# Attention scores and latent values of a hybrid decoder trunk: which halves of the tensor array two products use

**Trace summary.** The page is one execution under the profiler, slowest core; times in us unless marked ns, Lnnn a source line. Parts: engine busy times, 40 slices in busy tenths (PEclk is TensorE's granted clock), DMA queues, the critical chain, the costliest instruction groups (busy, mean ns, idle before and its releaser), DMA issues.

```text
span 752.8 us, 11701 instructions
## 1 busy us (share of the span) xinstructions
PE 728.3 (97%) x4960; PEld 557.7 (74%) x4960; DVE 411.5 (55%) x572; ACT 271.5 (36%) x371; POOL 164.4 (22%) x109
## 2 busy tenths in 40 slices
PE   8999999999999899999999999999999999999994
PEld 6998999999998643444489999989999876344441
DVE  4677456665465723443575745756554855253345
ACT  3565544545433111111247355455353420111122
POOL 2984694000020010000000448900000101000000
PEclk9999999999999999999999999999999999999997
DMA  8736675334398889999426467543436897899941
GB/s 330 298 116 209 192 252 179 113 116 150 127 389 304 354 298 387 421 421 420 162 73 251 149 205 236 200 159 113 148 132 244 315 406 293 306 421 419 422 191 57
DMA packets 30670, 187.78 MB, mean 249 GB/s; under 512 B 4052, under 2 KB 4632, under 8 KB 10008
## 3 DMA queue, kind: packets, MB, share of 16 engines
q1 hardware_dynamic: 24768, 173.03, 59.9%
q10 hardware_dynamic: 4120, 7.68, 3.1%
q0 software_dynamic: 1728, 6.29, 2.3%
HBM read 180.36 MB, written 3.15 MB: 244 GB/s over the span
## 4 chain that ended last, share of the span: by engine, by line
PE 82%; DVE 8%; POOL 5%; ACT 2%; DMA 2%; issue 1%; DVEq 0%; POOLq 0%; SPq 0%; ACTq 0%
PE ps L1754 15%; PE ps L1360 14%; PE ps L1362 13%; PE ps L1361 13%; PE ps L1795 8%; PE ps L1590 3%; DVE w_lo L863 2%; PE ps L1476 2%; PE ps L1810 2%; PE ps L1775 2%; PE ps L1811 2%; PE ps L1599 1%; POOL full_turns L780 1%; PE ps L1725 1%; POOL tables L781 1%; DMA pos_i<-positions 1%
## 5 line engine op out<-in xcount | busy, mean ns | idle before, releaser
L863 DVE TENSOR_TENSOR w_lo<-raw,w_hi 128x2048 fp32r<-128x2048 f32 x68 | 154.9, 2284 | 75.9 <-ACT w_hi L486 75.5
L1360 PE MATMUL ps<-hT_hi,w_lo 128*128 128x256 f32 x640 | 184.4, 288 | 0.0
L1361 PE MATMUL ps<-hT_lo,w_hi 128*128 128x256 f32 x640 | 181.0, 283 | 0.0
L1362 PE MATMUL ps<-hT_hi,w_hi 128*128 128x256 f32 x640 | 181.0, 283 | 0.0
L486 ACT ACTIVATE w_hi<-raw 128x2048 fp32r<-128x2048 f32 x68 | 121.0, 1785 | 165.2 <-PE ps L1362 153.4
L1360 PEld LDWEIGHTS ps<-hT_hi,w_lo 128*128 128x128 f32 x640 | 122.1, 191 | 3.5 <-issue 3.1
L1361 PEld LDWEIGHTS ps<-hT_lo,w_hi 128*128 128x128 f32 x640 | 122.2, 191 | 0.2
L1362 PEld LDWEIGHTS ps<-hT_hi,w_hi 128*128 128x128 f32 x640 | 122.2, 191 | 0.0
L1754 PE MATMUL ps<-ring,xg 128*64 128x512 f32 x512 | 112.7, 593 | 0.0
L1754 PEld LDWEIGHTS ps<-ring,xg 128*64 128x64 f32 x512 | 36.4, 137 | 71.1 <-issue 70.8
L1259 DVE TENSOR_TENSOR xt<-xt,ps 128x512 f32<-128x512 f32 x64 | 39.7, 681 | 78.0 <-PE ps L1811 77.5
(11 more groups left out here) (263 smaller groups left out, 1258.0 us busy)
## 6 DMA issues: line engine op xcount, KB each, us to landing
ring<-moe_weights SPq DMA_DIRECT2D x96, 1024.0 KB, 12.8
raw<-mix_weights SPq DMA_DIRECT2D x64, 1024.0 KB, 5.0
x_rows<-xt ACTq DMA_DIRECT2D x4, 512.0 KB
raw<-mix_weights SPq DMA_DIRECT2D x4, 384.0 KB, 4.6
cst<-constants ACTq DMA_DIRECT2D x1, 1083.0 KB, 5.9
xt<-x SPq DMA_DIRECT2D x2, 512.0 KB, 4.6
raw<-mix_weights SPq DMA_DIRECT2D x2, 512.0 KB, 9.9
out<-hn SPq DMA_DIRECT2D x2, 512.0 KB, 2.7
```

The source lines that it names most:

```text
L863: dve.tensor_tensor(lo[:, 0:width], raw[:, u % RAW_SLOTS, 0:width], hi[:, 0:width].bitcast(F32), ALU.subtract).then_inc(split_lo, 1)
L1360: pe.matmul(out_, lhs[1], rhs[0], start=start, stop=False, **kw)
L1361: pe.matmul(out_, lhs[0], rhs[1], start=False, stop=False, **kw)
L1362: return pe.matmul(out_, lhs[0], rhs[0], start=False, stop=stop, **kw)
```

**Timings so far.**

| what | value |
|---|---|
| time, median of 3 runs | 760.52 us (755.87 to 761.03) |
| the profiled execution | 754.65 us, span 752.8 us, granted clock 0.993 |
| TensorE busy | 728.3 us, 97% of the span |
| VectorE, ScalarE, GpSimd busy | 55%, 36%, 22% |
| the chain that ended last | TensorE 82%, VectorE 8%, GpSimd 5%, ScalarE 2%, DMA 2% |
| the stretch 109 to 157 us (gates 0 to 5, layer 0) | TensorE 47.77 of 48.00 us, VectorE 29.66, ScalarE 25.68 |
| the stretch 157 to 181 us | TensorE 23.70 of 24.00 us, VectorE 14.33, ScalarE 10.16 |
| VectorE mask operation, 128x384 and 128x768 (line 1023) | 556 and 959 ns at the shortest and longest, x16 |
| VectorE mask operation of a pair job, 128x768 (line 1016) | 957 ns, x4 |

**Computes.**

```python
def mla_attention(...):                       # 4 heads, causal
    sc = (jnp.einsum('bqhd,bkhd->bhqk', qn, k_nope) + jnp.einsum('bqhd,bkd->bhqk', qr, k_rope)) * scale
    p = jax.nn.softmax(jnp.where(causal, sc, NEG), axis=-1)
    return jnp.einsum('bhqk,bkhd->bqhd', p, v)

DIL_CONFIGS = ((128, 1), (512, 4), (2048, 16))    # three sets of window and dilation
for gi, (window, dilation) in enumerate(DIL_CONFIGS):
    qg = apply_rope(dil[:, :, gi, 0], pos)
    kg = apply_rope(dil[:, :, gi, 1], pos)
    o_g, lse_g = dilated_group_attention(qg, kg, dil[:, :, gi, 2], window, dilation)
alpha = jax.nn.softmax(jnp.stack(lses, axis=0), axis=0)
o_c = jnp.sum(alpha[..., None] * jnp.stack(outs, axis=0), axis=0)

branches = jnp.stack([o_a, o_b, o_c], axis=2)
merged = jnp.sum(sigmoid(gate_logits) * einsum('bsnc,ncd->bsnd', branches, w_branch), axis=2)
```

**Patch.** The columns of the weights of the second set's queries and keys (`d1q`, `d1k`) are laid with the two heads of each pair swapped, so head h of set 1 lies in the other row half. The scores of a `dil` job go in the order set 0, set 1, set 2, the outputs of sets 0 and 2 to one bank and that of set 1 to the other; mask and values follow the order 0, 2, 1. In a `pair` job the heads of set 1 land in the other bank, and the one mask operation of VectorE becomes four smaller ones. The values of two `mla` heads are multiplied together, after the second of them, with the heads alternating between the column halves; both heads' transposes are kept in `pT` (three blocks each).

```diff
-WITH_VALUES = [j for j, (kind, h, _) in enumerate(JOBS) if kind != "dil" or h % 2 == 1]
+WITH_VALUES = [j for j, (kind, h, _) in enumerate(JOBS) if kind == "pair" or h % 2 == 1]
+
+DIL_ORDER = (0, 2, 1)
...
-            return pT2 if JOBS[j][0] == "dil" and JOBS[j][1] % 2 else pT
+            if JOBS[j][0] == "mla":
+                return pT[:, 3 * (JOBS[j][1] % 2):3 * (JOBS[j][1] % 2) + 3, :]
+            return (pT2 if JOBS[j][0] == "dil" and JOBS[j][1] % 2 else pT)[:, :, :]
...
-                return [(0, 512 * e + 128 * g, 128, (g, e)) for g in range(3) for e in range(2)]
-            w = 128 * (b + 1)
-            return [(b, g * w, w, g) for g in range(3)]
+
+                return [(0, 512 * i + 128 * g, 128, (g, (i + (g == 1)) % 2)) for g in range(3) for i in range(2)]
+
+            return [(b, DIL_ORDER.index(g) * SEQ, SEQ, g) for g in range(3)]
...
-                    if j == 0:
+                    if j < 2:
                         act.wait_ge(roped, layer * len(ROTATIONS) + 7)
...
-                        mask = const("dil_mask0").unsqueeze(1).broadcast_to([P, 2, 384])
-                        chain(dve.scalar_tensor_tensor(out=by_head, in0=ps[:, 4:6, 0:384], scalar=HEAD ** -0.5, in1=mask,
-                                                       op0=ALU.mult, op1=ALU.add))
+                        for e in range(2):
+                            for lo, bank_ in ((0, 4 + e), (1, 5 - e)):
+                                outer = lambda a: a.rearrange("p (g n) -> p g n", g=3)[:, lo::2, :]
+                                ins = dve.scalar_tensor_tensor(out=outer(by_head[:, e, :]), in0=outer(ps[:, bank_, 0:384]),
+                                                               scalar=HEAD ** -0.5, in1=outer(const("dil_mask0")),
+                                                               op0=ALU.mult, op1=ALU.add)
+                        chain(ins)
...
-                            q_, k_ = dq[g][half(h), h // 2, qs], dk[g][half(h), h // 2, 0:n]
+
+                            q_, k_ = dq[g][half(h + (g == 1)), h // 2, qs], dk[g][half(h + (g == 1)), h // 2, 0:n]
...
-                    if j in (0, HEADS):
-                        pe.wait_ge(o_ready, layer * BRANCHES + (1 if j == 0 else 2))
+                    if j in (1, HEADS):
+                        pe.wait_ge(o_ready, layer * BRANCHES + (1 if j == 1 else 2))
                     if kind == "mla":
-                        to = OV[half(h), (h // 2) * SEQ:(h // 2 + 1) * SEQ]
-                        cols = slice(h * HEAD, (h + 1) * HEAD)
-                        pe.matmul(to, mv[:, 0, cols], pT[:, 0:2, :].rearrange("p a b -> p (a b)"), start=True, stop=False)
-                        ins = pe.matmul(to[:, P:SEQ], mv[:, 1, cols], pT[:, 2, :], start=False, stop=True)
+
+                        for part in range(2):
+                            for e in range(2):
+                                to = OV[half(e), (h // 2) * SEQ + part * P:(h // 2 + 1) * SEQ]
+                                cols = slice((h - 1 + e) * HEAD, (h + e) * HEAD)
+                                p_ = pT[:, 3 * e + 2 * part:3 * e + 2 + part, :].rearrange("p a b -> p (a b)")
+                                ins = pe.matmul(to, mv[:, part, cols], p_, start=part == 0, stop=part == 1)
...
-        c["dil_mask1"] = np.concatenate([m[P:, :] for m in dil], 1)
+        c["dil_mask1"] = np.concatenate([dil[g][P:, :] for g in DIL_ORDER], 1)
...
+            elif name in ("d1q", "d1k"):
+
+                lo, n = col[name]
+                by_head = w_in[:, lo:lo + n].reshape(D_MODEL, HEADS // 2, 2, HEAD)
+                part = rows_of_chunks(by_head[:, :, ::-1].reshape(D_MODEL, n))
```

More of the change, by code:

```diff
@@ L644, in out_of_transposes @@
                         act.wait_ge(av_done, av_count(layer, j - 1))
-                    act.activation(turned(j)[:, 0:n, :], TR[:, 0:128 * n], ACT.Copy).then_inc(pT_ready, 1)
+                    act.activation(turned(j), TR[:, 0:128 * n], ACT.Copy).then_inc(pT_ready, 1)
                 exps(0)
@@ L1584, in scores @@
                             (g, e), i = g, h // 2
-                            q_, k_ = dq[g][half(e), i, qs], dk[g][half(e), i, 0:n]
+                            q_, k_ = dq[g][half(e + (g == 1)), i, qs], dk[g][half(e + (g == 1)), i, 0:n]
                         elif kind == "mla":
@@ L1615, in values @@
                         for i in range(n):
+                            g = i if b == 0 else DIL_ORDER[i // 2]
                             for e in range(2):
@@ L1619, in values @@
                                 p_ = pT[:, 3 * e + i, :] if kind == "pair" else (pT, pT2)[e][:, i, :]
-                                ins = pe.matmul(to, dv[i // (b + 1)][:, i % (b + 1), cols], p_,
+                                ins = pe.matmul(to, dv[g][:, i % (b + 1), cols], p_,
                                                 start=i == 0, stop=i == n - 1)
```

**Outcome.** Run time went down by 1.1%.

The changed kernel took 747.83 us (median of 4 executions, 747.18 to 749.51), the kernel before 758.19 us beside it (median of 4, 754.17 to 761.03): a ratio of 0.9885 with a 95% interval of 0.985 to 0.9921. The two profiled executions lie closer together, 754.65 and 748.16 us, 6.5 us apart. Executions of either kernel differ by about 5 us, mostly with the clock granted to TensorE over the span (0.986 to 0.988 in some, 0.989 to 0.995 in most), which has to be known to read the medians.

What follows compares the result with a forecast made beforehand. The prediction took TensorE to bound the kernel in the jobs. Savings of 3.5 us (dilated scores) and 2.6 us (latent values) made 6.1, less 0.3 for waiting about 5.8 net: 754.5 us, between 749.5 and 758.5.

Steps and rivals of the forecast that it cites:

- TensorE bounds the jobs, so its saving comes off the end: In the jobs TensorE is busy 47.77 of 48.00 us, so its savings should shorten the span almost in full.
- Three dilated scores take 1.05 us instead of 1.49, 3.5 us in all: Dilated jobs: set 1 in the other row half overlaps, saving 0.44 us in each of eight jobs, 3.5 us.
- A pair of latent heads saves 0.65 us, 2.6 in all: Latent values: two heads overlapped take 0.9 to 1.0 us instead of 1.60; four pairs save 2.6 us.
- The longer mask costs some waiting, 0.3 us: Pair jobs: four VectorE masks take 1.4 us for 0.96, mostly in slack; with a possible job 4 wait, 0.3 us off.
- From 760.52 us down by 5.8 to 754.5: Whole kernel: about 5.8 us net saving, 0.8%, giving 754.5 us, between 749.5 and 758.5.

Runs made afterwards that it cites:

- the dilated part alone: Kernel before plus set 1 in the other row half, order 0, 2, 1 and four mask operations; latent values one head at a time: ratio 0.9937.
- the latent part alone: Kernel before plus joint values of two latent heads, alternating between column halves, without the new dilated layout, order and masks: ratio 0.9958.

**Why the prediction was wrong.**

The change made the kernel about 7.3 us faster (755.1 to 747.8 us, medians of the executions with a granted clock of 0.989 or more), and the cause is TensorE: products of 64 rows or 64 columns that used to stand alone now run two at a time in the two halves of the array. In the traces the jobs of the two layers, the stretches with the attention of the latent and the dilated mixer, take 6.93 us less. With the dilated part alone they take 3.31 us less, with the latent part alone 3.46. The mechanism was forecast rightly; the start of the sum was wrong, and one of its terms too small.

- *TensorE bounds the jobs, so its saving comes off the end.* Right. Its busy time in the jobs fell by 6.97 us and the jobs by 6.93; the wait for normalised scores went from 0.7 to 0.8 us, so VectorE did not come to bound the projections.
- *Three dilated scores take 1.05 us instead of 1.49, 3.5 us in all.* Right: 1.05 to 1.06 us in the traces, and with this part alone TensorE was busy 3.42 us less. The halves are the reason: with the new order and the other bank, but all three sets in one row half, the scores took 1.49 us and nothing was saved. The page "TensorE: Matmul & The Clock Gate" of the Trainium skill, Part 3, "Measured speedup vs the span model", counts about 4 ns for the issue of each further tile in a pack of products that run at once, measured there with tiles of 32 rows or columns. The trace agrees, for halves of 64 rows and to its 0.01 us: both starts stand at 152.61 us. "TensorEngine Tiling (Array Packing)" of the Trainium skill, "Gotcha 1: PSUM Pressure", has different row halves write to different banks; no run here had two row halves write to one bank at once.
- *A pair of latent heads saves 0.65 us, 2.6 in all.* Too small; with this part alone the jobs took 3.46 us less. The values of two heads together were put at 0.9 to 1.0 us and took 0.80, as long as those of one head before, so a pair saves 0.80 of its 1.60 us and four pairs 3.2. What the sum left out besides is the way from the scores to the values: behind latent scores the values started 0.75 us after them, and where no values follow any more the projection starts after 0.47. So an iteration without its values lost 0.98 us for the first pair of heads, and 0.79 for the second, whose values stood behind the scores of a pair job, where that way is equally long with and without them. The overlap makes most of it: with both heads forced into one column half, one written over the other, their joint values took 1.44 us instead of 0.80, and only 0.75 of the 3.46 us stayed. That the difference between 1.44 and 0.80, 0.64 us, comes out near the forecast 0.65 is chance, as the forecast reckoned from two separate heads at 1.60 us.
- *The longer mask costs some waiting, 0.3 us.* Nearly nothing: the four operations took 1.15 us where 1.4 was estimated, and the chain ended 0.55 us ahead of the transposes that need it (143.05 against 143.60). The two waits of TensorE for normalised scores stand at latent jobs, ahead of these masks.
- *From 760.52 us down by 5.8 to 754.5.* This step put the time outside the range. 760.52 was the median of three executions between 755.87 and 761.03, and two of them lay at the upper end. 54 executions of the same kernel beside the experiments have a median of 756.0, and the 40 with a granted clock of 0.989 or more one of 755.1. The profiled execution of 754.65 us was shown beside it and would have been the better start: less the forecast 5.8 it is 748.9, inside 1.1 us of the measured 747.83; less the 6.93 of the traces it is 747.7. The spread was named, but the range was laid around a centre 5 us too high and reached only 5 us down. Chance has a part in the measured difference as well: of the four executions of the kernel before beside the result two took over 760 us, of the changed kernel none took more than 749.51, so the 10.4 us between the two medians are about 3 us more than the change is worth.

So the saving was forecast about 1.1 us short of the 6.93 in the traces, by the latent values above all, and the start was about 5.4 us too high (760.52 against 755.1).

The path from job to end can be followed by comparing starts in the two traces. The jobs of layer 0 start 0.67 us earlier and end 4.07 earlier. Then the gathers of the changed kernel run at half the clock for a while, which those of the kernel before did not do in this layer, and 1.3 us go back (the gathers start 4.06 us earlier and end 2.79 earlier). The jobs of layer 1 start 3.18 us earlier and end 6.71 earlier, and the span ends 6.5 us earlier. In layer 1 both executions have such a stretch of low clock. Without the one in layer 0 the profiles would probably lie farther apart than 6.5 us.

**What to carry to other kernels.**

Where TensorE is the bound and small products stand in the way of large ones, put two of them in different row or column halves next to each other: here two then cost what one did (two latent heads 0.80 us, as one head before). Where a stay at small products falls away between larger ones, read what it is worth from the start of what stands before it to the second product behind it, since the step into the small products counts too. And where the executions before fall in two groups, begin the sum from the group in which most of them lie, and lay the range around both.

**What the hardware showed that was not expected.**

What it costs to go from one kind of product to another depends on both. Behind latent scores, which use 96 rows, products of 64 columns started 0.75 us after the first score and full-array products 0.47 us after it; behind scores in 64 rows it was 0.87 us for either. The first full-array product kept its successor back 0.30 us behind latent scores and 0.22 us behind the values (124.44 to 124.66 before the change), where 0.12 is usual in the projection. The four stays at latent values that fall away were worth 0.75 us by themselves, as measured with both heads in one column half and so without overlap.

The granted clock does not fall in every execution at the same place. In both traces TensorE waits about 1.5 us for the router in layer 0, runs a few small products, and waits 0.5 us before the gathers. Timeline of TensorE in the kernel before, then in the changed one:

```profile
254.00 0.72 PE L1706 MATMUL ps<-hot,exact_cst 128*128 128x16 f32 x5 [1.48 <-DVE hot L1166]
...
256.03 0.51 PE L1725 MATMUL ps<-sel,xlo 128*128 128x256 f32 x2 [0.49 <-DVE sel L1220]
256.38 0.40 PE L1725 MATMUL ps<-sel,xhi 128*128 128x256 f32 x2
256.61 0.40 PE L1725 MATMUL ps<-sel,xlo 128*128 128x256 f32 x2
```

```profile
249.94 0.72 PE L1720 MATMUL ps<-hot,exact_cst 128*128 128x16 f32 x5 [1.47 <-DVE hot L1175]
...
251.97 0.80 PE L1739 MATMUL ps<-sel,xlo 128*128 128x256 f32 x2 [0.50 <-DVE sel L1229]
252.57 0.63 PE L1739 MATMUL ps<-sel,xhi 128*128 128x256 f32 x2
253.00 0.63 PE L1739 MATMUL ps<-sel,xlo 128*128 128x256 f32 x2
```

Two gather products take 0.23 us in the first and 0.43 in the second, where the granted clock is 0.50 (252 to 254 us), that is 1.2 GHz instead of 2.4. The waits are the same, and the drop does not go with the kernel: a later trace of the changed kernel has none at these gathers (two products in 0.24 us behind waits of 1.49 and 0.50 us), and one of two later traces of the kernel before has it (0.43 us), while the other has not. The execution of the kernel before with the drop in both layers took 755.61 us, the one with it in layer 1 alone 753.84. Whether the 5 us between executions at a clock of 0.986 and of 0.99 and more are lost in such drops is not shown, as no trace of an execution at the lower clock was taken.
